# Attention on one core: a step's second group of transposed probabilities goes to the third bank of the scores

**Profiler page.** One profiled execution on the slowest core, in us unless ns is written; L12 is line 12 of the kernel. 1 busy time (PEld: TensorE's weight loads), 2 busy tenths in 40 slices (PEclk: granted clock), 3 DMA queues, 4 the chain that ended last, 5 costly groups with the idle time before them and its releaser, 6 DMA issues.

```text
span 1252.5 us, 17826 instructions
## 1 busy us (share of the span) xinstructions
PE 1176.4 (94%) x6127; PEld 914.2 (73%) x6127; DVE 882.4 (70%) x1125; ACT 740.0 (59%) x891; POOL 82.9 (7%) x136
## 2 busy tenths in 40 slices
PE   4999999899999995999899999999999999999975
PEld 3898799789879984888766667666766676667641
DVE  7455535654564566666788898889888988898825
ACT  7354445444444536222467777777777777777714
POOL 0020020111100000011200000000000000000023
PEclk9999999999999998999899999999999999999988
DMA  6254363345431005563499999999999999999938
GB/s 188 70 115 121 86 143 92 83 118 117 119 83 51 1 18 190 200 234 139 154 380 381 387 388 406 390 391 391 407 390 391 391 407 390 389 392 403 356 97 332
DMA packets 86214, 306.29 MB, mean 245 GB/s; under 512 B 14664, under 2 KB 39240, under 8 KB 61600
## 3 DMA queue, kind: packets, MB, share of 16 engines
q1 hardware_dynamic: 67680, 241.83, 51.2%
q0 software_dynamic: 11328, 38.80, 11.4%
q10 hardware_dynamic: 7168, 25.17, 6.0%
HBM read 254.36 MB, written 51.41 MB: 244 GB/s over the span
## 4 chain that ended last, share of the span: by engine, by line
PE 55%; DVE 2%; POOL 1%; DMA 1%; issue 1%; ACT 0%; DVEq 0%; POOLq 0%; ACTq 0%
PE banks L129 17%; PE banks L130 17%; PE banks L131 17%; PE banks L1634 2%; POOL e_y L1722 1%; PE bank L1228 1%; DMA e_y<-yrows,slot_of 1%; PE bank L1677 1%; PE banks L1203 1%; PE banks L1662 0%; DMA yrows<-m_ys 0%; DVE e_res L1752 0%; ACT m_ys L1457 0%; DVE m_xl L1589 0%; PE banks L1214 0%
## 5 line engine op out<-in xcount | busy, mean ns | idle before, releaser
L1585 DVE TENSOR_TENSOR ring_l<-raw,ring_h 128x2048 fp32r<-128x2048 f32 x192 | 436.4, 2287 | 66.2 <-ACT ring_h L1447 64.2
L1447 ACT ACTIVATE ring_h<-raw 128x2048 fp32r<-128x2048 f32 x192 | 367.9, 1919 | 123.9 <-PE banks L131 123.9
L129 PE MATMUL banks<-ring_h,m_xh 128*96 128x512 f32 x512 | 206.9, 404 | 6.5 <-DVE m_xl L1589 4.5
L131 PE MATMUL banks<-ring_h,m_xl 128*96 128x512 f32 x512 | 202.7, 396 | 0.0
L130 PE MATMUL banks<-ring_l,m_xh 128*96 128x512 f32 x512 | 202.4, 395 | 0.0
L129 PEld LDWEIGHTS banks<-ring_h,m_xh 128*96 128x96 f32 x512 | 83.2, 163 | 52.3 <-issue 15.5
L143 PE MATMUL a_pj<-zl,a_wh 128*128 128x348 f32 (+1 forms) x416 | 109.9, 355 | 0.0
L143 PE MATMUL a_pj<-zh,a_wh 128*128 128x348 f32 (+1 forms) x416 | 109.6, 354 | 0.0
L131 PEld LDWEIGHTS banks<-ring_h,m_xl 128*96 128x96 f32 x512 | 83.1, 162 | 36.3
L143 PE MATMUL a_pj<-zh,a_wl 128*128 128x348 f32 (+1 forms) x416 | 108.1, 350 | 0.0
L130 PEld LDWEIGHTS banks<-ring_l,m_xh 128*96 128x96 f32 x512 | 83.4, 163 | 32.0
(11 more groups left out here) (250 smaller groups left out, 1856.3 us busy)
## 6 DMA issues: line engine op xcount, KB each, us to landing
raw<-in_w_gate_dram SPq DMA_DIRECT2D x64, 1024.0 KB, 9.4
raw<-in_w_up_dram SPq DMA_DIRECT2D x64, 1024.0 KB, 8.7
raw<-in_w_down_dram SPq DMA_DIRECT2D x64, 1024.0 KB, 8.7
xrows<-a_kl POOLq DMA_DIRECT2D x51, 256.0 KB, 4.9
a_raw<-in_w_in_dram SPq DMA_DIRECT2D x24, 512.0 KB, 4.0
m_xg<-xrows ACTq DMA_DIRECT2D x32, 384.0 KB, 8.1
yrows<-m_ys ACTq DMA_DIRECT2D x32, 384.0 KB, 7.0
yrows<-a_kl POOLq DMA_DIRECT2D x33, 256.0 KB, 4.9
```

The costliest lines, as they stand in the source:

```text
L129: nc.tensor.matmul(out, xh, wh, start=first, stop=False)
L131: return nc.tensor.matmul(out, xl, wh, start=False, stop=last)
L1447: nc.scalar.activation(wh[s][:], raw[j][:], ACT.Copy).then_inc(S["w_hi"], 1)
L1585: nc.vector.tensor_tensor(wl[s][:], raw[j][:], wh[s][:].bitcast(F32), ALU.subtract).then_inc(S["w_lo"], 1)
```

**Old kernel.**

| | before |
|---|---|
| time, median of 3 (lowest to highest) | 1253.97 us (1253.07 to 1254.49) |
| profiled execution: time, span | 1254.29 us, 1252.5 us |
| TensorE busy | 1176.4 us (94%) |
| TensorE weight loads | 914.2 us (73%) |
| VectorE busy | 882.4 us (70%) |
| ScalarE busy | 740.0 us (59%) |
| 60 to 490 us, where the attention is: TensorE busy | 407.92 of 430 us |
| the same: VectorE, ScalarE busy | 230.12, 202.04 us |
| granted TensorE clock from 60 to 490 us | 1.00 |

**Computes.**

```python
def forgetting_attention(q, k, v, f_logit):
    ...
    def block(args):
        qi, ci, pi = args
        s = jnp.einsum('bhqd,bkhd->bhqk', qi, k, preferred_element_type=jnp.float32) * scale
        s = s + ci[..., None] - cum[:, :, None, :]
        s = jnp.where(pos[None, :] <= pi[:, None], s, -jnp.inf)
        p = jax.nn.softmax(s, axis=-1)
        return jnp.einsum('bhqk,bkhd->bqhd', p.astype(v.dtype), v)
```

**Patch.** The second group of a step is turned in the third bank of `s3`, the first and third in `pt` as before (`rooms`). `freed` holds for each group the number of the last one before it in the same bank, and TensorE waits for that one's split, where it waited for the split of the group right before. Two waits keep the shared bank apart from the scores: the scores of a head's last tile wait, before their third bank, for the split of all groups turned so far; and in such a step the second group waits until VectorE has taken the maximum of the scores. In steps with two groups the filler passes move: three stood between the groups, now one (none where the step is the first of its projection), and the rest comes after the second. In steps with three groups none stands between the first and second.

```diff
--- before.py
+++ after.py
@@ -174,6 +174,8 @@
     STEPS = 2 * NT
     before = [sum(len(g) for g in GR[:s]) for s in range(STEPS + 1)]
     NGR = before[-1]
+    room_of = [a % 2 for g in GR for a in range(len(g))]
+    freed = [max((m + 1 for m in range(n) if room_of[m] == room_of[n]), default=0) for n in range(NGR)]
     NPV = STEPS // 2
     TAPS = 3
     FT = CW // P
@@ -224,6 +226,7 @@
         pj = c.ps(ctx, "a_pj", [P, 3 * BANK])
         po_pt = c.ps(ctx, "a_po_pt", [P, 2 * BANK])
         po, pt = po_pt[:, 0:BANK], po_pt[:, BANK:2 * BANK]
+        rooms = [pt, s3[:, 2 * BANK:3 * BANK]]
         names = ("split_hi", "split_lo", "projected", "q_hi", "q_lo", "k_hi", "k_lo", "v_copied", "v_turned", "v_hi",
                  "v_lo", "v_again", "scored", "topped", "probs", "turned", "pt_hi", "pt_lo", "pv_done", "half_copied", "o_added",
                  "rden_done", "spread", "meta_kept", "o_scaled", "squared", "averaged", "rooted", "mixed", "cb_in", "taps_in",
@@ -479,17 +482,17 @@
 
                                 act.wait_ge(S["pv_done"], i * NPV + r // 2)
                             for a, group in enumerate(GR[r]):
-                                n = before[r] + a
+                                n, room = before[r] + a, rooms[a % 2]
                                 act.wait_ge(S["turned"], i * NGR + (n + 1))
                                 cols = slice((r % 2) * P, (r % 2) * P + P)
                                 tiles = [kt for kt in group if kt != "meta"]
                                 if tiles:
                                     ins = nc.scalar.activation(
                                         pth[:, tiles[0]:tiles[-1] + 1, cols],
-                                        pt[:, 0:len(tiles) * P].rearrange("p (t q) -> p t q", q=P), ACT.Copy)
+                                        room[:, 0:len(tiles) * P].rearrange("p (t q) -> p t q", q=P), ACT.Copy)
                                 if "meta" in group:
                                     at = len(tiles) * P
-                                    ins = nc.scalar.activation(pth[0:META, NT, :], pt[0:META, at:at + 2 * P], ACT.Copy)
+                                    ins = nc.scalar.activation(pth[0:META, NT, :], room[0:META, at:at + 2 * P], ACT.Copy)
                                 ins.then_inc(S["pt_hi"], 1)
                                 if a == 0 and s < STEPS:
                                     softmax(s)
@@ -643,18 +646,18 @@
                         if 1 <= s <= STEPS:
                             r = s - 1
                             for a, group in enumerate(GR[r]):
-                                n = before[r] + a
+                                n, room = before[r] + a, rooms[a % 2]
                                 dve.wait_ge(S["pt_hi"], i * NGR + (n + 1))
                                 cols = slice((r % 2) * P, (r % 2) * P + P)
                                 tiles = [kt for kt in group if kt != "meta"]
                                 if tiles:
                                     kt = slice(tiles[0], tiles[-1] + 1)
                                     ins = nc.vector.tensor_tensor(
-                                        ptl[:, kt, cols], pt[:, 0:len(tiles) * P].rearrange("p (t q) -> p t q", q=P),
+                                        ptl[:, kt, cols], room[:, 0:len(tiles) * P].rearrange("p (t q) -> p t q", q=P),
                                         pth[:, kt, cols].bitcast(F32), ALU.subtract)
                                 if "meta" in group:
                                     at = len(tiles) * P
-                                    ins = nc.vector.tensor_tensor(pth[LOW:LOW + META, NT, :], pt[0:META, at:at + 2 * P],
+                                    ins = nc.vector.tensor_tensor(pth[LOW:LOW + META, NT, :], room[0:META, at:at + 2 * P],
                                                                   pth[0:META, NT, :].bitcast(F32), ALU.subtract)
                                 ins.then_inc(S["pt_lo"], 1)
                         if s == 6:
@@ -718,10 +721,12 @@
             def _(pe):
                 pe.sem_inc(S["projected"], 2)
 
-                def scores(s):
+                def scores(i, s):
                     h, q = s // NT, s % NT
                     count, n = pieces(q)
                     for b in range(count):
+                        if b == 2:
+                            pe.wait_ge(S["pt_lo"], i * NGR + before[s - 1])
                         for k in (kh, kl):
                             nc.tensor.matmul(s3[:, b * BANK:b * BANK + n], qs[:, h, q * P:(q + 1) * P], k[:, h, b * n:(b + 1) * n],
                                              start=k is kh, stop=k is kl)
@@ -795,7 +800,7 @@
                         t, a, b = filler[s]
                         n = len(GR[s - 1]) if 1 <= s <= STEPS else 1
                         ahead = 0 if a == 0 and s >= 1 else 1
-                        cuts = [a, b - 2, b, b] if s == 0 else [a, a, a + 3, b] if n >= 2 else [a, a + 2 * ahead, b, b]
+                        cuts = [a, b - 2, b, b] if s == 0 else [a, a, a + 3, b] if n == 3 else [a, a, a + ahead, b] if n == 2 else [a, a + 2 * ahead, b, b]
                         return [(t, x, y) if x < y else None for x, y in zip(cuts, cuts[1:])]
 
                     def fill(part):
@@ -834,7 +839,7 @@
                             if s >= 1:
 
                                 pe.wait_ge(S["topped"], i * STEPS + (STEPS + s))
-                            scores(s)
+                            scores(i, s)
                         if s >= 1:
                             fill(parts[0])
                         if s >= 3 and s % 2 == 1:
@@ -857,30 +862,34 @@
                             r = s - 1
                             pe.wait_ge(S["probs"], i * STEPS + (r + 1))
                             for a, group in enumerate(GR[r]):
-                                n = before[r] + a
-                                if n >= 1:
-
-                                    pe.wait_ge(S["pt_lo"], i * NGR + n)
+                                n, room = before[r] + a, rooms[a % 2]
+                                if freed[n]:
+
+                                    pe.wait_ge(S["pt_lo"], i * NGR + freed[n])
+                                if a == 1 and s < STEPS and pieces(s % NT)[0] == 3:
+
+                                    pe.wait_ge(S["topped"], i * STEPS + (STEPS + s + 1))
                                 at = 0
                                 for kt in group:
                                     if kt == "meta":
                                         pe.wait_ge(S["meta_kept"], i * NPV + (r + 1) // 2)
                                         for b, probs in enumerate((meta_probs[:], tp[1][:, 0:META])):
-                                            mm = nc.tensor.transpose(pt[0:META, at + b * P:at + (b + 1) * P],
+                                            mm = nc.tensor.transpose(room[0:META, at + b * P:at + (b + 1) * P],
                                                                      probs, c.ident[:])
                                     else:
-                                        mm = nc.tensor.transpose(pt[:, at:at + P],
+                                        mm = nc.tensor.transpose(room[:, at:at + P],
                                                                  tp[r % 2][:, META + kt * P:META + (kt + 1) * P],
                                                                  c.ident[:])
                                     at += P
                                 mm.then_inc(S["turned"], 1)
-                                fill(parts[1 + a] if a < 2 else None)
-                                if final and s == STEPS and a < 2:
-
-                                    if a == 0:
+                                b = a if len(GR[r]) < 3 else a - 1
+                                fill(parts[1 + b] if 0 <= b < 2 else None)
+                                if final and s == STEPS and 0 <= b < 2:
+
+                                    if b == 0:
                                         pe.wait_ge(S["topped"], i * STEPS + (STEPS + STEPS))
                                         pe.wait_ge(S["c_squared"], i + 1)
-                                    average(s3, u, "c_averaged", a * BANK, (a + 1) * BANK)
+                                    average(s3, u, "c_averaged", b * BANK, (b + 1) * BANK)
                         elif s > STEPS:
 
                             pe.wait_ge(S["rden_done"], i + 1)
```

**Estimate beforehand.** TensorE's own chain was taken to bound the attention. Of 3.8 us of waits a trip, some 2.1 us are gained plus 0.5 us hidden; four trips give 10 us, so 1244.0 us, between 1239.5 and 1249.5.

**Effect.** The kernel now needs 1.2% less time.

The kernel with the change takes 1238.69 us (1238.08 to 1239.4) against 1253.07 us: a ratio of 0.9884, 95% interval 0.9874 to 0.9894, or 14.4 us less. The forecast was 1244.0 us with 1239.5 as its lowest; the direction was right and the size too small.

The account below looks back on a forecast made before the run.

Parts of the forecast that it names:

- The main cause: Attention, 60 to 490 us: transposes wait for VectorE's split in one bank, 15.3 us in 33 waits; two banks remove most.
- That the time saved on TensorE moves the end: Attention: all the gain is on TensorE's own chain, the expert stage begins after it, so the end moves by as much.
- The step that failed: Attention waits for the split: each costs about 0.15 us more than its row shows, entered as 0.5 us a trip.
- The second step that failed: Attention's four trips: waits taken as 3.8 us in each, with some 2.1 us gained per trip before the 0.5 us correction.
- What the third bank gives back: Scores of each head's last tile wait for the second group's split; about 1.0 to 1.3 us a trip stays or returns.
- the wait for the maximum in the last step: Second head's last step: the second group waits for the maximum, ready at 253.18, with no filler ahead of it.
- The three-group step: First step of the next head: about two thirds of 0.69 us go, third group still waits; 0.5 us a trip deducted.
- The strongest way to the other side: Third bank's new wait costs over 1 us in both heads of each trip, delaying maxima: about 1256 us; slower, chance 0.04.

**Why the gain came, and why it was sized too small.**

The attention takes its eight heads two at a time, in four trips. Step s of a trip computes the scores of one tile of queries and turns the probabilities of the tile before it by transposes, in one to three groups; each head has eight tiles, so a trip has 16 steps and two more to finish. Each group must be copied by ScalarE and subtracted by VectorE (its split) before its bank is written again. Filler passes are matmuls of a projection that a later part needs, 0.48 us each, put between the pieces.

**The main cause.** Before the change, every second and third group of transposes had to wait until VectorE had split the group before, in the one bank they shared: 15.3 us of waits in the attention. The second bank takes them away. With the bank alone, and the filler passes left in place, the kernel took 1236.1 us against 1253.4; with the passes moved alone it took 1288.7. The measured 14.4 us is the bank's work, and the moved passes are at best neutral.

**That the time saved on TensorE moves the end** was right. In the trace the attention ends 17.5 us earlier (the closing `average` at 470.78 us instead of 488.32), the expert stage begins 16.1 us earlier (its first transposes at 620.3 instead of 636.4), and the span is 15.9 us shorter. Of the 17.5 us, 1.3 come from an earlier start that this part varies by anyway, and 1.6 are lost behind the attention.

**The step that failed: what a wait costs beyond its row was counted for a few waits, and all have it.** This is the term of the sum that was too small. The forecast took the idle time in front of the matmuls, 15.3 us, and added 0.15 us for each wait, since a matmul's row runs on after the next could have begun. It then let this correction enter with 0.5 us in a trip, as if three waits had it. The runs show 1.8 to 2.0 us in every trip. From the first scores to the closing `average`, all waits of TensorE, in us:

| trip | 1 | 2 | 3 | 4 | all |
|---|---|---|---|---|---|
| idle in front of matmuls, before | 3.78 | 3.99 | 3.88 | 7.51 | 19.2 |
| the same, after | 2.40 | 2.52 | 2.18 | 3.57 | 10.7 |
| the rows show as gained | 1.38 | 1.47 | 1.70 | 3.94 | 8.5 |
| gained | 3.42 | 3.47 | 3.54 | 5.80 | 16.2 |
| gained beyond the rows | 2.04 | 2.00 | 1.84 | 1.86 | 7.7 |

The last line was forecast as 0.5 us a trip, 2 us in all. The 5.7 us between are nearly the whole of what the forecast fell short by in the attention, 16.2 us against 10.4 (2.1 and 0.5 us in each of four trips). The size of one correction was nearly right: where a single wait was taken away in a step of trip 2, its step gained 0.16 to 0.23 us more than the row shows. But eight or nine waits for the split went in each trip, against two or three that came or stayed, and a few more stand in no matmul row at all. The weight loads of TensorE have rows of their own in the profile, and these show the hole between two instructions. Trip 2 before the change, start, duration, what, idle before:

```profile
200.94 0.09 PEld L869 LDWEIGHTS a_po_pt<-ident,a_meta_probs 128*16 128x16 f32 x1 [0.46 <-issue]
205.64 0.14 PEld L872 LDWEIGHTS a_po_pt<-ident,a_tp 128*128 128x128 f32 x1 [0.36 <-DVE a_ptl L652]
210.09 0.20 PEld L872 LDWEIGHTS a_po_pt<-ident,a_tp 128*128 128x128 f32 x2 [0.70 <-DVE a_ptl L652]
216.15 0.31 PEld L872 LDWEIGHTS a_po_pt<-ident,a_tp 128*128 128x128 f32 x3 [0.26 <-DVE a_ptl L652]
220.64 0.42 PEld L872 LDWEIGHTS a_po_pt<-ident,a_tp 128*128 128x128 f32 x4 [0.97 <-DVE a_ptl L652]
222.78 0.09 PEld L869 LDWEIGHTS a_po_pt<-ident,a_meta_probs 128*16 128x16 f32 x1 [0.82 <-issue]
```

And the same stretch after the change:

```profile
206.70 0.19 PEld L731 LDWEIGHTS a_s<-a_kh,a_qs 128*128 128x128 f32 x1 [0.60 <-DVE a_pth L660]
215.03 0.09 PEld L877 LDWEIGHTS a_po_pt<-ident,a_meta_probs 128*16 128x16 f32 x1 [0.61 <-issue]
```

That is 3.57 us of holes before and 1.21 after, a difference of 2.36 us; these steps (4 to 8) became 1.99 us shorter. The matmul rows of the same places show 1.80 us before and 0.64 after, a difference of 1.16 us, little more than half of it. The waits at 205.64 and 216.15 stand in no matmul row at all, yet the first alone gave 0.30 us. In the first head a wait gave its hole in the weight loads less about 0.1 us (0.46 gave 0.33, 0.70 gave 0.60), in the second less about 0.2 us or a little more (1.12 gave 0.86, 0.65 gave 0.44, 0.87 gave 0.67). Over the whole attention the holes fell by 20.6 us (49.2 to 28.6), the matmul rows by 8.5 us, and 16.2 us were gained. So here the gain lies between the two.

A wait that only grows is shown in full: with the passes moved alone, the idle time in front of matmuls grew from 19.2 to 56.5 us, by 37.3, and the attention became 37.4 us longer, while the holes in the weight loads stayed as many (90 and 88). So what the rows hide goes with a wait as such, not with its length.

The Trainium skill says on its page "Perfetto Trace Analysis", section "Tensor Engine Instruction (MATMUL, LD_WEIGHTS)", that the profiler computes a matmul's end from its size instead of observing it. By that rule holes between matmuls can look too small, and the trace agrees: 1.16 us shown for 1.99 us gained.

**The second step that failed: four trips taken as alike, and here luck covered it.** The forecast divided the waits by four and left a net gain of 2.1 us in each trip before its correction, 8.4 us in all. The rows show 8.5 us, but as 1.4, 1.5 and 1.7 us in the first three trips and 3.9 in the last: two errors that cancel. The first three trips had 3.1, 3.3 and 3.2 us of waits for the split, the last 5.8, of which 3.9 us stand in its last two turning steps (1.55, 1.26, 0.55 and 0.55), where the last trip has no filler passes. These two steps gained 2.3 us by themselves, net of the new wait before the third bank. The kernel with only these steps put back in one bank took 1241.5 us; its trace needs 3.7 us more there than the whole change, since it has both the old waits and the new one.

**What the third bank gives back** was right in kind and nearly in size. The forecast put what stays or returns at 1.0 to 1.3 us in a trip. The new waits in front of the third bank are 1.46, 1.49 and 1.48 us in the first three trips and 1.06 us in the last; in trip 2 they are 0.31 us in the first head (at 206.70) and this in the second:

```profile
242.53 0.42 PE L731 MATMUL a_s<-a_kh,a_qs 128*128 128x348 f32 x1 [1.18 <-DVE a_pth L660]
```

The forecast looked for the second head's part in the wait for the maximum in the last step instead, which hardly counts: in trip 2 the group starts at 245.13 us, 0.06 us after the maximum is ready (244.92 + 0.15) and 0.54 us behind the start of the group before it, which itself takes some 0.36 us. Against the step before, which the freed bank made shorter, little is left: in trip 2 the first head gained 0.60 and lost 0.39 us, the second gained 0.67 and lost 0.58. A kernel that turns the group in question in the old bank, and so has no wait before the third bank, was no faster (1241.5 us); its first head came out 0.03 us apart from the whole change in these two steps, its second 0.33 us worse. Whether a bank that nothing else uses would save these waits was not tried.

**The three-group step** (step 8, the first of the second head) gained 1.15 us in trip 2, where the forecast took away two thirds of the 0.69 us of idle time ahead of the second group and kept a wait for the third. The third group's wait did stay (0.33 us on the matmul's row). With the passes in their old place this step gained 1.74 us, so that part of the wait was made by moving passes behind the third group. Another part hangs on a load: at this step VectorE waited for the second head's row of forget biases, 1.55 us before and 1.57 us after the change.

**The strongest way to the other side**, that the third bank waits over 1 us in both heads of each trip, came about in one head of three trips: the waits are 5.5 us in all, and the attention still gained 16.2 us net. It could not turn the sign. The 1256 us of this rival had no sum behind it: two waits of 1 us a trip come to 8 us, which is less than the 10 us that the forecast gained, and what late maxima would add was not priced.

**What to carry to other kernels.**

A wait of TensorE that a change takes away gives a time between two figures: idle time in front of its matmuls, which here showed 8.5 of 16.2 us and some waits not at all, and the holes between its weight loads, which showed 20.6. A loop's trips are taken one by one, and above all the unrolled last one, where the work that hides waits has run out. When a buffer is borrowed from another stage, the wait that this makes can hand back most of the gain of the step before, as it did here. Moving the filler work was worth nothing by itself: it hid the waits where it stood.

**What was not expected of the hardware.**

**The clock behind the attention.** In both kernels TensorE waits 6.45 us before the output projection, and then runs it first at the lower of its two clock levels. That matmul starts at 496.73 us before and at 479.18 us after the change. Two stretches of four microseconds from about a microsecond ahead of it, first the kernel before, then the one after (PEclk is the granted clock; 0.50 is 1.2 GHz, 1.00 is 2.4 GHz):

```profile
core 0: us, PE busy (x) PEld busy (x) DVE busy (x) ACT busy (x) POOL busy (x), PEclk, DMA share, GB/s
496.00:500.00 4.00, 3.27 (x8) 2.63 (x9) 4.00 (x5) 4.00 (x6) 0.00 (x0) 0.50 1.00 288
500.00:504.00 4.00, 4.00 (x18) 3.22 (x17) 4.00 (x4) 2.71 (x3) 0.00 (x0) 0.94 0.10 1
```

```profile
478.00:482.00 4.00, 2.82 (x7) 2.27 (x8) 4.00 (x4) 4.00 (x5) 0.00 (x0) 0.52 1.07 310
482.00:486.00 4.00, 4.00 (x13) 3.14 (x12) 4.00 (x5) 3.17 (x4) 0.00 (x0) 0.63 0.13 10
```

The low level lasted longer after the change, and the time from that first matmul to the first transposes of the next stage was 19.50 us instead of 18.55, which is the 0.95 us that the output projection lost. In the other profiles it was 18.31 (the bank alone), 18.32 (the passes alone), 18.81 (the last steps in one bank) and 19.33 us (no wait before the third bank), so this varies by about a microsecond among kernels whose work here is the same. The Trainium skill, page "TensorE: Matmul & The Clock Gate", section "What's actually happening", says that the array is gated to 1.2 GHz after it has been idle; the rows behind the 6.45 us wait agree.

**A faster TensorE meets VectorE's side work.** In the second head VectorE also splits weights and computes the convolution. In trip 2 the maximum of step 14 starts 0.50 us after the last matmul of its scores before the change (245.87 and 246.37 us) and 0.81 us after it with the change, as VectorE is still busy with a weight split of 1.22 us:

```profile
237.08 1.22 DVE L534 TENSOR_TENSOR a_wl<-a_raw,a_wh 128x1024 fp32r<-128x1024 f32 x1
238.21 0.17 DVE L624 COPY a_meta_probs<-a_tp 128x16 f32<-128x16 f32 x1
238.57 1.11 DVE L633 CUSTOM_DVE_ANT_0 a_tp<-a_s,a_cb 128x912 f32<-128x912 f32 x1 [0.19 <-DVE a_meta_probs L624]
```

In the first head the maximum of the same step starts 0.50 us after its scores (202.25 and 202.75 us), and from its start to the start of the third bank it is 3.95 and 3.96 us in the two heads. So the late maximum accounts for 0.31 of the 0.87 us by which the third bank waits longer in the second head. The rest is mostly filler: step 14 has four passes between its scores and the next, step 6 five. No run took the weight split away; this is worked out from the rows.

**The start.** The first trip's scores began at 76.45 us before and 75.14 us after the change, and at 76.00, 75.38, 74.12 and 74.59 us in the four experiments. Nothing ahead of them differs in these kernels, so the 1.3 us between the profiles before and after is no more than this part varies.
